# Mixer attention of a two-block decoder: scores and weighted sums of two pairs of heads in one block of matmuls

### What is the reference?

```python
def hybrid_mixer(xn, w_in, conv_w_mix, w_proj_conv, w_proj_attn, b_gate, w_out):
    h = xn @ w_in                                  # 1024 -> 8 x 1024: b, c, h, q, k, v, two gates
    y_conv = b_c * causal_dwconv(c_c * h_c, conv_w_mix)
    o = stick_breaking_attention(q, k, v)          # 16 heads of 64
    merged = sigmoid(g_conv + b_gate[0]) * (y_conv @ w_proj_conv) \
           + sigmoid(g_attn + b_gate[1]) * (o @ w_proj_attn)
    return merged @ w_out

# stick_breaking_attention, for one block of queries:
z = einsum("bqhd,bkhd->bhqk", q, k) / sqrt(64)     # scores, s < t only
log_beta = log_sigmoid(z)
log_fail = where(causal, log_beta - z, 0)          # = -softplus(z)
survive = reverse_cumsum(log_fail) - log_fail
a = where(causal, exp(log_beta + survive), 0)      # weights
o = einsum("bhqk,bkhd->bqhd", a, v)                # weighted sums
```

### What does the change do?

- Scores are taken for two pairs at a time: at odd p, behind c(p), PE runs `scores(p-1)`, `scores(p)`, and from p = 3 on `attend(p-3)` and `attend(p-2)`. At even p nothing stands between c(p) and h(p).
- `survive(p-2)` stands behind q(p) for even p, and `survive(p-1)` (the second pair of the two) behind b(p). After the loop: gc0, `survive(6)`, ga0, `survive(7)`, pc0, `attend(6)`, `attend(7)`.
- The second pair's scores go to banks 6 and 7, so `sp`'s neighbours `fz`, `aw`, `f_hi` and `f_lo` have room for two pairs. The weighted sums of pairs 0 to 5 take two places in the ring of banks 0 to 3, ahead of h(p); those of 6 and 7 go to banks 4 and 6. The ring's later outputs move by the places so taken.
- ACT and DVE get the same steps in a new order.

The diff, without the lines that only rename a buffer or a bank:

```diff
+ATT_BANK, ATT_EARLIER, AFTER_ATT = {KT - 2: 4, KT - 1: 6}, {}, {}
...
-            _b = _at % 4
+            _b = (_at + len(ATT_EARLIER)) % 4
+        if _s == "h" and _i % 2 and _i > 2:
+            for _p in (_i - 3, _i - 2):
+                ATT_BANK[_p] = (_at + len(ATT_EARLIER)) % 4
+                ATT_EARLIER[_p] = max(m for m in range(_at) if BANK_OF[m] == ATT_BANK[_p])
+            _b = (_at + len(ATT_EARLIER)) % 4
...
 # ACT
             for p in range(KT):
                 feed(("q", p))
-                if p:
-                    weights_of(p - 1)
+                if p == 0:
+                    take_values_of(KT - 1)
+                if p % 2:
+                    if p > 1:
+                        weights_of(p - 2)
+                    feed(("c", p))
+                    softplus_part(p - 1)
+                    if p > 1:
+                        att_high(p - 3)
+                        att_high(p - 2)
+                    feed(("h", p))
+                    fail_high(p - 1)
+                    softplus_part(p)
                 else:
-                    take_values_of(KT - 1)
-                feed(("c", p))
-                softplus_part(p)
-                feed(("h", p))
-                fail_high(p)
-                if p:
-                    att_high(p - 1)
+                    if p:
+                        fail_high(p - 1)
+                    feed(("c", p))
+                    if p:
+                        weights_of(p - 2)
+                    feed(("h", p))
                 feed(("b", p))
...
+            fail_high(KT - 1)
             feed(("gc", 0))
+            weights_of(KT - 2)
+            feed(("ga", 0))
             weights_of(KT - 1)
...
 # DVE
                 if p:
-                    log_weight(p - 1)
+                    if p % 2 == 0:
+                        fail(p - 1)
                     feed(("b", p - 1))
                 feed(("q", p))
+                if p and p % 2 == 0:
+                    log_weight(p - 2)
...
                 feed(("c", p))
-                fail(p)
+                if p % 2:
+                    fail(p - 1)
+                    if p > 1:
+                        att_low(p - 3)
+                        att_low(p - 2)
+                elif p:
+                    fail_low(p - 1)
...
                 feed(("h", p))
-                fail_low(p)
+                if p % 2:
+                    fail_low(p - 1)
...
-                if p:
-                    att_low(p - 1)
+                if p and p % 2 == 0:
+                    log_weight(p - 1)
+            fail(KT - 1)
             feed(("b", KT - 1))
             conv_low(KT - 1)
+            fail_low(KT - 1)
...
             gate_raw("gc", 0, 0)
-            log_weight(KT - 1)
+            log_weight(KT - 2)
...
                     gate_raw("ga", j, 1)
+                    if j == 0:
+                        log_weight(KT - 1)
                     conv_branch(j)
                     if j == 0:
+                        att_low(KT - 2)
                         att_low(KT - 1)
...
 # PE
-                if p:
-                    survive(p - 1)
+                if p and p % 2 == 0:
+                    survive(p - 2)
                 project(("c", p), xhi, xlo, TC, T)
-                if p == 0:
-                    pe.wait_ge(S("v_turned"), KT)
-                scores(p)
-                if p:
-                    attend(p - 1)
+                if p % 2:
+                    if p == 1:
+                        pe.wait_ge(S("v_turned"), KT)
+                    scores(p - 1)
+                    scores(p)
+                    if p > 1:
+                        attend(p - 3)
+                        attend(p - 2)
                 project(("h", p), xhi, xlo, TC, T)
                 project(("b", p), xhi, xlo, TA, T)
+                if p and p % 2 == 0:
+                    survive(p - 1)
...
             project(("gc", 0), xhi, xlo, TA, T)
+            survive(KT - 2)
+            project(("ga", 0), xhi, xlo, TA, T)
             survive(KT - 1)
-            project(("ga", 0), xhi, xlo, TA, T)
             conv_projection(0)
+            attend(KT - 2)
             attend(KT - 1)
```

### What did one profiled run look like?

The page is one execution under the profiler, slowest core; times in us unless marked ns, Lnnn a source line. Parts: engine busy times, 40 slices in busy tenths (PEclk is TensorE's granted clock), DMA queues, the critical chain, the costliest instruction groups (busy, mean ns, idle before and its releaser), DMA issues.

```text
span 833.1 us, 16905 instructions
## 1 busy us (share of the span) xinstructions
PE 821.7 (99%) x6800; PEld 796.6 (96%) x6800; DVE 619.2 (74%) x1029; ACT 504.1 (61%) x875; POOL 128.8 (15%) x128
## 2 busy tenths in 40 slices
PE   8999999999999999999999999999999999999997
PEld 8999999999999999999999999999998999889896
DVE  6647998877666689767664478999888696568765
ACT  6446666555444576555554368787968554356655
POOL 1000000000000305443441100043515010000002
PEclk9999999999999999999999999999999999999999
DMA  8754435345565536655666625645545375654321
GB/s 305 268 158 138 157 108 173 127 153 180 190 187 181 178 100 205 200 181 186 191 195 186 189 95 164 197 141 196 172 140 171 111 233 180 192 165 140 128 101 51
DMA packets 39854, 139.82 MB, mean 168 GB/s; under 512 B 4433, under 2 KB 5089, under 8 KB 39649
## 3 DMA queue, kind: packets, MB, share of 16 engines
q1 hardware_dynamic: 38160, 135.91, 51.0%
q10 hardware_dynamic: 1616, 2.84, 1.0%
HBM read 137.67 MB, written 1.06 MB: 167 GB/s over the span
## 4 chain that ended last, share of the span: by engine, by line
PE 88%; DVE 7%; ACT 2%; POOL 1%; issue 1%; DMA 1%; DVEq 0%; SPq 0%; ACTq 0%; POOLq 0%
PE ps L1858 65%; PE ps L1923 5%; PE ps L1882 4%; PE ps L1861 4%; DVE weights_lo L1117 2%; PE ps L2043 1%; PE ps L2067 1%; PE ps L2328 1%; PE ps L2347 1%; PE ps L2054 1%; PE ps L1885 1%; ACT weights_hi L572 1%; PE ps L1979 1%; PE ps L2336 1%; DMA raw_weights<-weights_in 1%
## 5 line engine op out<-in xcount | busy, mean ns | idle before, releaser
L1117 DVE TENSOR_TENSOR weights_lo<-raw_weights,weights_hi 128x1024 fp32r<-128x1024 f32 x251 | 313.7, 1254 | 84.2 <-ACT weights_hi L572 83.0
L572 ACT ACTIVATE weights_hi<-raw_weights 128x1024 fp32r<-128x1024 f32 x250 | 262.1, 1053 | 142.1 <-issue 65.2
L1858 PE MATMUL ps<-x_hi,weights_hi 128*128 128x256 f32 (+3 forms) x1184 | 340.3, 287 | 0.3 <-DVE arena L1493 0.2
L1858 PE MATMUL ps<-x_lo,weights_hi 128*128 128x256 f32 (+3 forms) x1184 | 333.7, 282 | 0.0
L1858 PE MATMUL ps<-x_hi,weights_lo 128*128 128x256 f32 (+3 forms) x1184 | 333.1, 281 | 0.0
L1858 PEld LDWEIGHTS ps<-x_hi,weights_hi 128*128 128x128 f32 x1184 | 222.8, 188 | 4.5 <-issue 3.1
L1858 PEld LDWEIGHTS ps<-x_lo,weights_hi 128*128 128x128 f32 x1184 | 222.8, 188 | 0.7 <-issue 0.5
L1858 PEld LDWEIGHTS ps<-x_hi,weights_lo 128*128 128x128 f32 x1184 | 223.2, 189 | 0.0
L1858 PE MATMUL ps<-y_lo,weights_hi 128*128 128x256 f32 (+1 forms) x488 | 137.4, 282 | 0.0
L1858 PE MATMUL ps<-y_hi,weights_hi 128*128 128x256 f32 (+1 forms) x488 | 137.3, 281 | 0.0
L1858 PE MATMUL ps<-y_hi,weights_lo 128*128 128x256 f32 (+1 forms) x488 | 137.1, 281 | 0.0
(11 more groups left out here) (285 smaller groups left out, 1195.6 us busy)
## 6 DMA issues: line engine op xcount, KB each, us to landing
raw_weights<-weights_in SPq DMA_DIRECT2D x251, 512.0 KB, 3.7
arena<-decay_rows ACTq DMA_DIRECT2D x8, 256.0 KB, 3.7
masks<-masks_in SPq DMA_DIRECT2D x1, 1202.0 KB, 7.9
raw_weights<-weights_in SPq DMA_DIRECT2D x4, 256.0 KB, 5.4
hidden<-xT_in SPq DMA_DIRECT2D x3, 272.0 KB, 5.8
hidden<-xT_in SPq DMA_DIRECT2D x1, 276.0 KB, 3.1
gate_w<-gate_w_in ACTq DMA_DIRECT2D x1, 256.0 KB, 3.6
out<-arena ACTq DMA_DIRECT2D x1, 256.0 KB, 2.1
```

The lines of the kernel that those rows point to most:

```text
L572: a.sig(A(whi[:, s * CW:(s + 1) * CW], raw[:, (c % RAW) * CW:(c % RAW + 1) * CW], ACT.Copy), "hi_ready")
L1117: d.sig(TT(wlo[:, s * CW:(s + 1) * CW], raw[:, (c % RAW) * CW:(c % RAW + 1) * CW], whi[:, s * CW:(s + 1) * CW].bitcast(F32), ALU.subtract) ...
L1858: ins = mm(bank(BANK_OF[no])[:, 0:b - a], wt, x_[:, kt, a:b], start=s0, stop=s1)
```

### How fast was the old version?

| | us |
|---|---|
| time before, median of 3 runs (lowest to highest) | 834.76 (834.15 to 835.37) |
| the profiled execution, its own time | 834.96 |
| its span, first to last instruction | 833.1 |
| PE busy, of the span | 821.7 |
| DVE busy | 619.2 |
| ACT busy | 504.1 |
| the mixer's loop of 8 pairs, about | 60 to 180 after the start |

### What happened to the run time?

The kernel now needs 0.72% more time.

The changed kernel takes 840.49 us (median; 840.05 to 841.43) against 834.73 for the kernel before (median of four runs, one more than the 834.76 above): slower by 5.8 us, ratio 1.0072 (95% interval 1.0059 to 1.0084). The forecast was 838.7 in a range of 836.2 to 841.0. The sign and the range hold; the likeliest case is 1.8 us too low, and the time is that of the rival in which the clock falls (840.5).

A forecast was written before the change was run, and what follows sets the result against it. PE bounds the kernel (busy 99%), DVE close behind in the mixer. Against 834.96 us: -2.4 grouping, -0.26 old wait, +5.4 mixer's end, +1.2 banks give 838.9; from the median 834.76, 838.7 us, range 836.2 to 841.0.

The forecast's parts named there:

- the likeliest case: Whole kernel: the summed forecast of 838.7 us, given 45%.
- the rival in which the clock falls: PE's wait ahead of weights_of(7) at the mixer's end lowers its clock, costing 1.8 us more: 840.5 us; 20%.
- The sign: Whole kernel: slower than the kernel before by over 0.2%, chance 0.80.
- the mixer's end: Last survival sums 1.0 us late, then DVE and ACT call each other in turn before the last sums; 5.4 us lost.
- the ring of banks: At mq(0) in the last layer, PE waits for DVE to copy the output just finished; 1.2 us lost, bounds 0 and 1.4.
- What grouping saves: PE's blocks of scores and sums: four full blocks go, each with 0.60 us of shape change; 2.4 us saved.
- the seam: Scores to scores or sums to sums inside a block: eight new ones, taken at 0, at most 0.2 us each.
- The body at nothing: Pairs 0 to 7: no loss, under a cover of some 0.8 us at an odd pair's survival sums.
- One cover: In the body, POOL's copy of the q tail follows DVE's take of q at once and is 1.5 us early.
- the prediction's own signs of being wrong: No wait at the mixer's end sums, gaps in projections between blocks, or matmuls 0.24 us apart after the wait.

The follow-up runs named there:

- e4: Changed kernel with e1's renamed banks and DVE's and ScalarE's steps at the mixer's end reordered, log weights and exponentials ahead of weight chunks; 833.21 us, ratio 0.9983.
- e5: As e4, with another order at the mixer's end: fail(7) and fail_high(7) ahead of the convolution's last product; 832.18 us, ratio 0.9974 to the kernel before.
- e6: The e5 kernel with semaphore waits of a block's second scores and second sums put ahead of the first ones; 834.82 us.
- e2: Changed kernel with ScalarE's high half of the chunk behind ga0 made ahead of pair 6's exponentials; 839.16 us, spread 837.33 to 841.29, ratio 1.0050.
- e3: Changed kernel with seven additional matmuls, results unused, between the sums of pair 6 and those of pair 7; 839.14 us, ratio 1.0048.
- e1: Changed kernel with the last layer's banks renamed, so each output again has its former distance to its bank's earlier one; 839.16 us, ratio 1.0055.

### Why was the forecast right, and where it was not?

- **The sign.** Right, and for the reason given: the saving on PE is smaller than what the mixer's end and the ring of banks lose. e4 and e5 take both away, and the same grouping is a gain.
- **What grouping saves** (2.4): mis-sized, 1.5 by the account and 1.6 by the rows. The term that failed is the seam, taken at 0 with a bound of 0.2 us: 0.17 between two scores and 0.03 to 0.06 between two sums, four of each, 0.8 us in all. The seam inside a block (another head) was the wrong nearest row for another pair. What makes a seam cost is open; it isn't the semaphore waits there (e6).
- **The body at nothing**: right in the sum, PE waits nowhere in the loop. One cover was wrong: POOL's copy was not 1.5 us early but less than 0.1, mainly because it lasts 1.13 us at odd pairs and not 0.20 (e6).
- **The mixer's end** (5.4): 1.0 at the survival sums as forecast, 4.2 at the sums, 5.2 together. The chain between DVE and ACT was right in its order; DVE's `log_weight(7)` was forecast at 24.5 us after the scores of pair 6 and started at 24.6 (185.86 less 161.28). e2 shortens the wait by the 1.6 us that the order on ACT had cost.
- **The clock.** The step that made the likeliest number miss: the fall was a rival at 20%, priced 1.8 us. It came and cost 1.5, and with it one of the prediction's own signs of being wrong, matmuls 0.24 us apart after the wait (0.21 measured). e3 shows that idleness causes it. The end of the span, where the clock fell behind PE's last matmuls, was the better witness than the fact that PE had been busy before. The Trainium skill, "TensorE: Matmul & The Clock Gate", section "Why this matters for your kernels", warns of idle gaps between bursts of matmuls in mid-kernel, after which the engine is back at half rate. The trace agrees: 1.2 GHz after 3.5 us of idleness. In e2's profile the clock fell after a wait of 1.88 us too, with one of 0.51 us before the sums ahead of it.
- **The ring of banks** (1.2): right, 1.2 in the profile and 1.3 by e1.

With the seams and the clock in place the sum would have been 834.76 - 1.6 - 0.26 + 5.4 + 1.2 + 1.5 = 841.0, against 840.49. Of the 0.5 us too much, 0.2 is the mixer's end; the rest isn't accounted for. That the rival's 840.5 meets the result is therefore partly luck: its saving is 0.8 us too large, and a fall priced 0.3 us too high and these 0.5 us make up for it.

### What carries over to other kernels?

Where one engine is busy throughout, a reordering that saves it switches is decided by the two other queues: write out each engine's list at the place where a software pipeline ends, since work that was one pair deep is two pairs deep there and two in-order queues can call each other in turn. When a ring of buffers gets new members, look at every later place that counts its own buffers from a fixed start. And price a wait of a few microseconds on TensorE with the slow rows after it, not with the wait alone.

### What was not expected of the hardware?

- The fall of the clock differs from execution to execution: in the profile of the changed kernel the rows are slow from 188.1 to 191.5 us; in e1's, with the same end of the mixer, the granted clock is 0.50 from 188 to 194 us, and 0.87 in 194 to 195.
- A POOL copy of 128x16 takes 1.12 to 1.13 us where it starts beside DVE's two weight-chunk subtractions (102.44, 131.45 and 160.78 us in the changed kernel) and 0.20 us otherwise (116.62, 145.94). That the two engines hinder each other is read from the coincidence and was not tested.
- Survival sums whose inputs came just in time ran 0.28 to 0.31 us apart in the changed kernel (from a row of L2099 to the next of L2100), 0.19 to 0.24 where the inputs were early (e5); only one of the rows shows a wait.
